# Pooling with the tokens as the held operand, and a modulation set moved one stage forward

## What was changed

- **Pooling.** The tokens are held in TensorE and the weights move: sixteen products of 256 columns (two strips of 64 tokens) instead of 32 of 72 columns. The window means are then two products with a matrix of constants, and the sums on GpSimd are gone.
- **One copy of the tokens.** The input is 512 columns (was 584), turned so that the core's own window comes first; GpSimd copies the own tokens out of it, instead of a transfer.
- **Modulation.** mod2 and mod3 move one place forward, so that the first mixer multiplies 24 tiles of mod1 to mod3 (was 16 of mod1 and mod2), and mod4 is multiplied while the experts are picked, not behind the first expert stage. Four of mod3's tiles stand ahead of the output projection in the ring and four behind it.
- **Projection tiles of the second mixer.** Six of twelve wait until the first expert stage has three tokens to go (was two, with five to go). The third projection takes 32 tokens in four strips (was 34 in two).
- **End.** The last gate row and the own tokens are made as rows during the last expert stage, the sum over experts is kept in four strips, and nothing is turned behind it. The last token's gather is two halves, u and then v.

```diff
-STREAM = (mods(0) + [("kv", 0), ("q1r", 0), ("q0", 0)] + mods(1)[:2] + [("p", 0), ("p", 1)] + mods(1)[2:] + mods(2) + row("wout", "wq0") + mods(3)
-          + mods(4) + row("cout") + mods(5) + row("wq1") + mods(6))
+EARLY = mods(0) + [("kv", 0), ("q1r", 0), ("q0", 0)] + mods(1)[:2] + [("p", 0), ("p", 1)] + mods(1)[2:] + mods(2)
+LATE = mods(4) + row("cout") + mods(5) + row("wq1") + mods(6)
+AHEAD = 4
+STREAM = EARLY + mods(3)[:AHEAD] + row("wout") + mods(3)[AHEAD:] + row("wq0") + LATE
...
+USED = EARLY + mods(3) + row("wout", "wq0") + LATE
...
-CIN_LATE = 2
+CIN_FIRST, CIN_EARLY = 2, 6
...
@@ sync
-            stream("wout")
+            stream("mod3")
             e.dma_start(keys[:], keys_t[0]).then_inc(S["keys_landed"], 16)
-            stream("mod3")
+            stream("mod4", TPW)
...
             for k in range(CIN_TILES):
-                if k == CIN_TILES - CIN_LATE:
-
-                    e.wait_ge(S["combined"], NT - GSLOTS)
+                if k == CIN_FIRST:
+
+                    stream("mod4")
+                if k == CIN_EARLY:
+
+                    e.wait_ge(S["dots"], NT - 3)
                 e.dma_start(big[:, k * TILE:(k + 1) * TILE], cin_t[k]).then_inc(S[f"cin_landed{k // TPW}"], 16)
...
@@ gpsimd
+                    if n == NT + TOK - 1:
+
+                        e.wait_ge(S["halved"], 1)
+                        by_half = uv[layer].rearrange("n (h d) -> (n h) d", h=2)
+                        for h in range(2):
+                            g.indirect_dma_start(ring[slot][:, h * D:(h + 1) * D], None, by_half,
+                                                 bass.IndirectOffsetOnAxis(ap=halves[:, h:h + 1], axis=0))\
+                                .then_inc(S["last_v" if h else f"gathered{slot}"], 16)
+                        continue
...
@@ tensor
-                for o in range(2):
-                    gi = 2 * k + o
-                    for c in range(NC):
-                        ins = mm(PS[:, 0, gi * WIN:(gi + 1) * WIN], w[:, c, o * P:(o + 1) * P], xa[:, c, KV:XA], start=c == 0,
-                                 stop=c == NC - 1)
...
+            for c in range(NC):
+                for k in range(2):
+                    ins = mm(PS[k * WIN:(k + 1) * WIN, 0, 0:CH], xa[:, c, qx], w[k][:, c, :], start=c == 0, stop=c == NC - 1)
...
+            for o in range(2):
+                ins = mm(PS[:, 0, 288 + o * 2 * NT:288 + (o + 1) * 2 * NT], hp[:, o * P:(o + 1) * P],
+                         const("band")[:, o * 2 * NT:(o + 1) * 2 * NT], start=True, stop=True)
...
+            for k in range(3):
+                mod_tile(2, k)
...
-            mod_row(1, 6)
+            mod_row(2, 3)
...
-                mod_tile(2, 2 * j)
-                mod_tile(2, 2 * j + 1)
+                mod_tile(3, 2 * j)
+                mod_tile(3, 2 * j + 1)
...
-            mod_row(3)
-            mod_turn(3)
+            mod_row(4)
+            mod_turn(4)
...
-            for k in range(TPW):
-                mod_tile(4, k)
             e.wait_ge(S["xf"], 2)
             for which in range(3):
...
-                if which == 0:
-                    mod_row(4, TPW)
...
+                for h in range(strips):
+                    ins = mm(PS[rows_ * h:rows_ * h + count, 2, 0:cols], band[:, NT - 1 - t:NT - 1 - t + count],
...
@@ vector
-            copy_half(2, TOK)
-            e.wait_ge(S["rows_turned"], 8)
-            residual(1, TOK, 1, 5, xt[:, :, 0:TOK]).then_inc(S["x_final"], 1)
+            ch(tt(out_rows, PS[:, 2, 0:D // QUARTERS], gate_rows, ALU.mult))
+            tt(out_rows, out_rows, own_rows, ALU.add).then_inc(S["x_final"], 1)
```

More of the change, by code:

```diff
@@ L36 @@
 QS = 64
-WIN = HALO + QS
-XA = KV + WIN
+WIN = QS
 KEYS = 128
@@ L94, with take @@
 PACK = [("c", 2 * NC), ("ident", P), ("modb", LAYERS * MODS * NC), ("norms", 2 * LAYERS * NC), ("qag", QC), ("kvag", KVC),
-        ("qg", 1), ("kg", 1), ("pools", GROUPS), ("cvw", 3 * NC), ("edge", 2), ("inside", WIN), ("cnt", GROUPS * NT),
+        ("qg", 1), ("kg", 1), ("pools", GROUPS), ("cvw", 3 * NC), ("edge", 2), ("band", GROUPS * NT),
         ("pair", 2), ("fold", ROPE), ("half", HALVES), ("first", 2)]
-ROPE_PACK = [("qgr", 1), ("kgr", 1), ("rot", ROPE), ("cosk", T), ("sink", T), ("cosq", QS), ("sinq", QS)]
+ROPE_PACK = [("qgr", 1), ("kgr", 1), ("rot", ROPE), ("cosk", T), ("sink", T)]
 def plan():
-    used, count, order = [(k - SLOTS, None) for k in range(SLOTS)], {}, [0]
-    def take(slots, user):
+    used, count = [(k - SLOTS, None) for k in range(SLOTS)], {}
+    def take(slots, user, when):
         slot = min(slots, key=lambda k: used[k][0])
         before = used[slot][1]
-        used[slot], order[0] = (order[0], user), order[0] + 1
+        used[slot] = (when, user)
         count[slot, user[0]] = fills = count.get((slot, user[0]), 0) + 1
@@ L114, in plan @@
     for layer in range(LAYERS):
-        last = through(("mod3", "mod6")[layer]) - 1
+        last = PLACE[("mod4", "mod6")[layer], TPW * MOD_SETS[(4, 6)[layer]][1] - 1]
         for n in range(n, last + 1):
             slots = range(SLOTS - (GSLOTS if STREAM[n][0] in BESIDE else 0))
-            at_tiles.append(take(slots, ("ring_used", n + 1)))
+            used_at = USED_AT[STREAM[n]]
+            at_tiles.append(take(slots, ("ring_used", used_at + 1), used_at + layer * NT))
         n = last + 1
         for t in range(COUNT[layer]):
-            at_tokens.append(take(range(SLOTS - GSLOTS, SLOTS), ("combined", FIRST[layer] + t + 1)))
+            at_tokens.append(take(range(SLOTS - GSLOTS, SLOTS), ("combined", FIRST[layer] + t + 1), n + layer * NT + t))
     return at_tiles, at_tokens
@@ L144, in through @@
 def through(name):
-    return 1 + max(n for n, tile in enumerate(STREAM) if tile[0] == name)
+    return 1 + max(n for n, tile in enumerate(USED) if tile[0] == name)
 TILE_AT, TOKEN_AT = plan()
@@ L214, in hybrid_kernel @@
         diag = scratch(2 * P, "p (b t) -> p b t", b=2)
-        assert at[0] <= end
-        at[0] = end
+        at[0] = max(at[0], end)
         ckv_sq = scratch(KVC * KV, "p (c t) -> p c t", c=KVC)
@@ L227, in hybrid_kernel @@
         hq_sq = scratch(QC * QS, "p (c t) -> p c t", c=QC)
-        hp = scratch(GROUPS * WIN, "p (g t) -> p g t", g=GROUPS)
-        sums_of = [scratch(GROUPS * WIN, "p (g t) -> p g t", g=GROUPS) for _ in range(len(WINDOWS))]
+        hp = scratch(2 * P)
         pooled = scratch(GROUPS * NT, "p (g t) -> p g t", g=GROUPS)
@@ L352, in send, with stream @@
                 e.dma_start(ring[slot][:, 0:s.shape[1]], s).then_inc(S[f"landed{slot}"], 16)
-            def stream(name):
+            def stream(name, k=None):
                 source = {"kv": win_t[0:1], "q0": win_t[1:2], "p": win_t[2:4], "wout": wout_t, "cout": cout_t,
@@ L359, in stream @@
                     source[f"mod{which}"] = mod_t[first * TPW:(first + rows_) * TPW]
-                while sent[0] < through(name):
+                last = PLACE[name, k] if k is not None else max(n for n, tile in enumerate(STREAM) if tile[0] == name)
+                while sent[0] <= last:
                     n = sent[0]
@@ L421, in _ @@
                 g.tensor_copy(wide_[:].rearrange("p (k n) -> p k n", k=2), const(name).unsqueeze(2).broadcast_to([P, 2, n]))                    .then_inc(S["wide"], 1)
[L424 to L435, removed]
+            for k in range(NC // 2):
+                e.wait_ge(S[f"x_landed{k}"], 16)
+                g.tensor_copy(x[:, 2 * k:2 * k + 2, :], xa[:, 2 * k:2 * k + 2, T + HALO:T + HALO + NT]).then_inc(S["own_copied"], 1)
             for layer in range(LAYERS):
@@ L703, in to_experts @@
                 ins.then_inc(S["rows_out"], 1)
+            def to_experts(layer, k, n):
+                e.wait_ge(S["xf"], k + 1)
+                if layer == 0:
+                    x_to_rows(n)
                 linear(f"wq{layer}", 1, xf, n)
@@ L733, in combine @@
                 e.wait_ge(S["coef"], n + 1)
+                if n == NT + TOK - 1:
+                    e.wait_ge(S["last_v"], 16)
                 band = coef[n % len(coef)]
-                for h in range(2):
-                    ins = mm(PS[64 * h:64 * h + count, 2, :], band[:, NT - 1 - t:NT - 1 - t + count],
-                             ring[TOKEN_AT[n][0]][:, D + h * HALF:D + (h + 1) * HALF], start=t == 0, stop=t == count - 1,
+                strips = strips_of(count)
+                rows_, cols = P // strips, D // strips
+                for h in range(strips):
+                    ins = mm(PS[rows_ * h:rows_ * h + count, 2, 0:cols], band[:, NT - 1 - t:NT - 1 - t + count],
+                             ring[TOKEN_AT[n][0]][:, D + h * cols:D + (h + 1) * cols], start=t == 0, stop=t == count - 1,
                              skip_group_check=True)
@@ L773, in _ @@
                 for k in range(TPW):
-                    ins = product(cin[:, which * TPW + k], k, 4 + which, xf, NT)
-                ins.then_inc(S["cin_out"], 1)
-                if which == 0:
-                    mod_row(4, TPW)
```

(73 more changed lines are left out.)

117 lines of the change are left out of this document (63 added, 54 removed).

## The program it belongs to

```python
def multiscale_pool(h, pool_w, pool_scale):          # layer 0
    ...
    for gi, w in enumerate(POOL_WINDOWS):
        lo = jnp.clip(pos - w // 2, 0, L)
        hi = jnp.clip(pos + w - w // 2, 0, L)
        cnt = (hi - lo).astype(jnp.float32)[None, :, None]
        csg = cs[:, :, gi]
        window_sum = jnp.take(csg, hi, axis=1) - jnp.take(csg, lo, axis=1)
        outs.append(window_sum / cnt - hf[:, :, gi])

def short_conv_mixer(xm, w_in, conv_w, w_out):       # layer 1
    h = xm @ w_in                                    # 1024 -> 3 x 1024
    bg, cg, hv = h[..., :D_CONV], h[..., D_CONV:2 * D_CONV], h[..., 2 * D_CONV:]
    u = cg * hv
    ...
    return (bg * conv) @ w_out

# per layer
mod = (s_c @ mod_w[i] + mod_b[i])                    # six rows of 1024
x = x + mod[2] * y
xf = modulate(rmsnorm(x, norm_ffn[i]), mod[3], mod[4])
x = x + mod[5] * peer_ffn(xf, peer_wq[i], peer_keys[i], peer_u[i], peer_v[i])
# peer_ffn: top 16 of 8 heads; u = u_tab[eid]; a = gelu(xc . u); sum of g * a * v_tab[eid]
```

## Baseline

| | |
|---|---|
| median of three runs | 536.63 us |
| profiled execution, its own time | 538.83 us |
| its span (slowest core) | 537.0 us, the eight cores 521.6 to 537.0 us |
| busy: TensorE, VectorE, ScalarE, GpSimd | 395.1, 189.3, 93.4, 70.9 us |
| moved by DMA | 160.64 MB, mean 299 GB/s |
| gathers (q0) and plain transfers (q1) | 69.21 MB and 91.12 MB |
| DMA busy, in tenths, 40 slices of 13.4 us | 8999998634089999999999999999999299999992 |
| granted TensorE clock, mean | 0.744 |

### One profiled run, no edit

The page is one execution under the profiler, slowest core; times in us unless marked ns, Lnnn a source line. Parts: engine busy times, 40 slices in busy tenths (PEclk is TensorE's granted clock), DMA queues, the critical chain, the costliest instruction groups (busy, mean ns, idle before and its releaser), DMA issues.

```text
span 537.0 us, 4989 instructions; the slowest of 8 cores (521.6 to 537.0 us)
## 1 busy us (share of the span) xinstructions
PE 395.1 (74%) x1862; PEld 146.1 (27%) x1862; DVE 189.3 (35%) x485; ACT 93.4 (17%) x240; POOL 70.9 (13%) x95
## 2 busy tenths in 40 slices
PE   3768999998798684354788776379977357867785
PEld 1203488632253231011212111022343111211121
DVE  0334120224110334434537553120223665534443
ACT  3300100131312121003111311111002113111111
POOL 3000001100000003011323231000000222322320
PEclk9956975996598798555857587559988757577857
DMA  8999998634089999999999999999999299999992
GB/s 224 343 335 336 340 337 270 223 128 186 0 266 319 369 315 332 348 336 353 341 323 330 319 341 329 349 343 349 334 342 357 76 319 317 342 339 337 345 392 82
DMA packets 23864, 160.64 MB, mean 299 GB/s; under 512 B 3584, under 2 KB 3712, under 8 KB 4896
## 3 DMA queue, kind: packets, MB, share of 16 engines
q1 hardware_dynamic: 14336, 91.12, 50.0%
q0 software_dynamic: 9504, 69.21, 38.1%
HBM read 160.19 MB, written 0.13 MB: 299 GB/s over the span
## 4 chain that ended last, share of the span: by engine, by line
PE 43%; DMA 35%; issue 11%; DVE 6%; ACT 2%; SPq 1%; POOL 0%; DVEq 0%; POOLq 0%; ACTq 0%
DMA ring<-uv,index 29%; PE PS L493 8%; PE PS L736 6%; PE PS L472 6%; DMA ring<-mod_t 6%; PE PS L539 3%; DVE ring L1215 3%; PE PS L587 3%; PE PS L727 2%; PE PS L601 2%; PE PS L623 1%; PE PS L647 1%; PE PS L646 1%; PE PS L666 1%; SPq L352 1%
## 5 line engine op out<-in xcount | busy, mean ns | idle before, releaser
L736 PE MATMUL PS<-ring,coef 128*34 128x512 f32 (+1 forms) x264 | 103.7, 877 | 91.7 <-ACT coef L945 90.6
L1215 DVE CUSTOM_DVE_ANT_0 ring<-ring,PS 128x1024 f32<-128x1024 f32 x66 | 80.6, 1221 | 129.8 <-DMA ring<-uv,index 99.0
L446 POOL DMA_INDIRECT ring<-uv,index x66 | 62.8, 951 | 362.2 <-DVE index L1165 210.7
L727 PE MATMUL PS<-x_rows,pick_row 98*128 98x512 f32 x132 | 65.1, 588 | 0.0
L472 PE MATMUL PS<-ring,scol 128*32 128x512 f32 (+1 forms) x448 | 56.0, 628 | 9.3 <-DMA ring<-mod_t 9.2
L727 PEld LDWEIGHTS PS<-x_rows,pick_row 98*128 98x128 f32 x132 | 27.1, 255 | 83.2 <-issue 69.8
L941 ACT ACTIVATE gelus<-dots 128x1 f32<-128x1 f32 x66 | 13.4, 203 | 198.9 <-DVE dots L1215 198.9
L736 PEld LDWEIGHTS PS<-ring,coef 128*34 128x34 f32 (+1 forms) x264 | 11.6, 131 | 131.0 <-ACT coef L945 124.4
L472 PEld LDWEIGHTS PS<-ring,scol 128*32 128x32 f32 x448 | 13.0, 118 | 41.0 <-DMA ring<-mod_t 19.4
L493 PE MATMUL PS<-big,xf 128*34 128x512 f32 x96 | 21.0, 593 | 0.0
L945 ACT ACTIVATE coef<-gelus,gateT 128x1 f32<-128x1 f32 x66 | 19.5, 295 | 2.4 <-ACT gelus L941 0.3
(11 more groups left out here) (223 smaller groups left out, 354.2 us busy)
## 6 DMA issues: line engine op xcount, KB each, us to landing
ring<-mod_t SPq DMA_DIRECT2D x48, 1024.0 KB, 15.6
big<-cin_t SPq DMA_DIRECT2D x12, 1024.0 KB, 35.9
ring<-wq_t SPq DMA_DIRECT2D x8, 1024.0 KB, 11.8
ring<-win_t SPq DMA_DIRECT2D x4, 1024.0 KB, 32.6
ring<-wout_t SPq DMA_DIRECT2D x4, 1024.0 KB, 6.6
ring<-cout_t SPq DMA_DIRECT2D x4, 1024.0 KB, 18.7
big<-xa_in SPq DMA_DIRECT2D x4, 584.0 KB, 9.7
big<-qb_w SPq DMA_DIRECT2D x1, 1152.0 KB, 33.2
```

What stands on the lines that cost most here:

```text
L446: g.indirect_dma_start(ring[slot][:], None, uv[layer], bass.IndirectOffsetOnAxis(ap=index[:, group, col:col + 1], axis=0))\
L727: ins = mm(PS[:, 4 + 2 * (n % 2) + k, :], pick_row[:, t:t + 1].broadcast_to([64 + NT, P]), x_rows[:, k * 512:(k + 1) * 512], start=True, s ...
L736: ins = mm(PS[64 * h:64 * h + count, 2, :], band[:, NT - 1 - t:NT - 1 - t + count], ring[TOKEN_AT[n][0]][:, D + h * HALF:D + (h + 1) * HAL ...
L1215: v_.tensor_tensor_reduce(out=first, in0=first, in1=PS[:, b:b + 2, :].rearrange("p b t -> p (b t)"), scale=1.0, scalar=0.0, op0=ALU.mult, ...
```

## Expected

The prediction took the stream from memory to bound the kernel: 536.6 us less 25 for the eight tiles, 5 for the hole behind the first expert stage and 2.5 for the end made 504 us, range 494 to 517.

## Measured

Change in run time: -5.8%.

The changed kernel takes 504.77 us (median of four runs, 503.24 to 505.64) against 536.06 us for the kernel before beside it: a ratio of 0.9418, with a 95% interval of 0.9375 to 0.9460. The forecast was 504 us with a range of 494 to 517.

A forecast was written before the change was run, and what follows sets the result against it.

The forecast's parts named there:

- Eight tiles at 337 GB/s are 25 us, and the gap behind shrinks by 5: 8.4 MB pass through the first mixer's hole, taking 25 us off later stages; the hole behind the first expert stage shrinks 5.
- mere relief for that stage: First expert stage: six projection tiles held back, so it loses company and gets some 20 to 25 us shorter.
- Behind it TensorE loses eight modulation tiles, 9.8 us: Behind the first expert stage: TensorE work of 6.18 + 3.57 us goes; the stage should then wait for its weights.
- What the narrower third projection gives: Behind the first expert stage: the narrower third projection and the moved row work give TensorE some 4 us.
- The first mixer comes out even, 8 us against 8: First mixer: eight more tiles cost TensorE about 8 us; token-stationary pooling gives back about 8 of its 13.86.
- The end gives about 2.5 us: End of the kernel: gates and tokens ready as rows and half a gather on the last token give about 2.5 us.
- The feared end, 545 us: Strongest way to slower: eight tiles at low clock, late modulation and held projection tiles; 545 us, chance of slower 0.02.

## Review

### Why the prediction was right, and which of its terms were not

**The main cause.** The kernel is bound by its stream from memory, at 334 to 345 GB/s in the windows of 19 us and more in which it is full (DMA share 1.00), and the gain is a gap closed: in the second half of the first mixer the DMA engines were busy 0.46 of 67 us before and 0.86 after, and the rate rose from 160 to 280 GB/s, 8.0 MB more. Those bytes no longer stand in the later stages. By medians over the cores, the first expert stage went from 142.8 to 125.3 us and the stage behind it from 74.6 to 64.0, 28.1 of the 34.2 us that the span lost; the end gave 3.7. The mixer's median is as long as before (155.8 and 155.6 us).

With the modulation sets and the rule for the projection tiles put back, and all else kept, the kernel took 528.1 us on a chip where the one before takes 545.27 (0.9715), and both stages were long again, 144.9 and 72.0 us. The other way round, with only the order and the rule changed on the old kernel, it took 520.66 us where the one before takes 546.38 (0.9525). So of the 5.8 percent the ordering is between half, by what its loss costs, and four fifths, by what it gives alone; the rest is pooling, tokens, third projection and end together.

**"Eight tiles at 337 GB/s are 25 us, and the gap behind shrinks by 5."** Right in sum: 30 forecast, 28.1 measured over the two stages. The first expert stage gave 17.5 where 20 to 25 were forecast, and the stage behind it 10.6. The Trainium skill puts the limit of memory bandwidth per core near 358 GB/s (DMA: Bandwidth & Descriptors, Specifications); the traces agree for those windows, which stay below it, but single slices of 13.4 us in the page before read 369 and 392 GB/s.

**What the prediction didn't see: the gain needs the held tiles.** It took the six projection tiles held back until late in the first expert stage as mere relief for that stage, and an expectation drawn from it said that holding only two would change little, as the bytes are the same. With two held the kernel took 522.38 us where the one before takes 545.27 (0.9552 against 0.9418 for the whole), the first expert stage was back at 144.2 us, and 10 us of gap opened behind it: DMA share 0.48 for 20 us. The move takes eight tiles out of the ring's traffic behind the first expert stage. What is left there soon fills the ring, and then the stream stops while TensorE works on projection tiles in a buffer of their own. Only transfers that need no ring buffer can fill that time. In numbers, the two stages together took 216.9 us in the old order, 205.9 with the sets moved and two tiles held, and 190.8 with six held (in a kernel that had only the pooling's products in their old form), all on one chip: 11.0 us for the move, 15.1 for the four tiles more. In the old order, six held with four modulation tiles sent in their place won nothing (218.1 us). Whether six held without that exchange would do something there was not tried.

**"Behind it TensorE loses eight modulation tiles, 9.8 us."** It was told as a gain of that stage but kept out of the sum, and that was right. With the sets put back and these products cut to 16 of 512 columns the kernel took 532.47 us (0.9785), and the stage 73.2 us against 72.0 with all of them. It waited for bytes. (What the narrower third projection gives, also told there, wasn't tried by itself.)

**"The first mixer comes out even, 8 us against 8."** Even it was, but both sides were too large where the clock held, and that they met was in part luck. Before, the pooling's products took 7.37 us on the five cores whose granted clock was 1.00, and 13.93 us on the three where it was 0.50; the 13.86 us that the prediction started from are those of the slowest core, one of the three. The new products take 3.67 us at 1.00, so they save 3.7 us there, not 8. The eight tiles more cost less than 8 as well: with the new pooling, the mixer's median was 152.0 us in the old order and 155.6 in the new one, 3.6 us. With the old pooling the new order cost 0.8 us between cores at 1.00 and 2.2 between cores at 0.50; by the medians over all cores it looks like 10.9 us (155.8 to 166.7), as five cores were at 0.50 there and three before.

The end of a core's mixer goes far more with the clock. With the old products it came at 154.6 to 161.9 us on the ten cores of three kernels that had them at 1.00, and at 164.6 to 176.0 us on the fourteen at 0.50; the kernel's time is that of its slowest core. With the new products none of 48 cores had 0.50 all through them. The Trainium skill names this very exchange, a moving side of 64 swapped with the held one and put in two column strips (TensorEngine Tiling (Array Packing), When to Use Tiling). The trace agrees, and shows where it comes from: at clock 1.00, in two kernels that differ in nothing else, the products went from 7.30 to 3.67 us and their weight loads from 7.23 to 2.28.

**"The end gives about 2.5 us."** It gave 3.7: 6.9 us from the last product to the end before, 3.2 after. How much of it is the halved gather was not tried by itself.

**The feared end, 545 us,** with late last tiles of modulation and late projection tiles, didn't come. The longest waits of TensorE for bytes between the expert stages of the changed kernel, before the first gather of the second, are 1.2 to 1.7 us (us of idle in brackets):

```profile
364.65 1.07 PE L487 MATMUL PS<-ring,scol 128*32 128x256 f32 x16 [1.17 <-DMA ring<-mod_t]
...
390.96 1.07 PE L487 MATMUL PS<-ring,scol 128*32 128x256 f32 x16 [1.68 <-DMA ring<-mod_t]
```

The split stays coarse in one point: the intervals of the ratios are one to three per cent wide, and the kernels ran on three chips, so that the share of pooling, tokens, third projection and end (0.011 by the first chip's ratio against the ordering alone, 0.023 to 0.030 by the others) stays loose. The stages that the ordering shortens are surer than the ratios, but they come from one profiled execution of each kernel.

### What to carry to other kernels

When transfers set the time, list the stretches in which the DMA engines are idle and ask for each what stops the queue; bytes moved into such a stretch can be worth nearly their full transfer time later on (28.1 us here, where the transfer time and the gap behind made 30), and an exchange of tiles where the stream is already full won nothing. When they leave a stage, look for the gap that opens there: a ring that is full because its consumer is busy with something else stops the whole queue, and transfers with a buffer of their own are what can be sent meanwhile. TensorE work inside such a stretch isn't free: it frees the buffers, so make it short before more of it is put there. And when a median over cores jumps, look at the cores one by one, with the granted clock beside each: a jump of 10.9 us here was mostly three cores at the low clock in one kernel and five in the other.

### What the hardware showed unexpectedly

The same products of the old pooling took 13.8 us on one core and 7.3 us on another of the same run, at granted clocks of 0.50 and 1.00. In the three kernels that have them, three, five and six of eight cores were at 0.50 all through; in the six profiles with the shorter new products, none of 48. What decides which cores fall is not shown.

The mixers of those two cores ended at 176.0 and 156.2 us, and the products are 6.5 of these 19.8 us; behind them the granted clock was 0.77 on the one and 0.93 on the other. In the changed kernel too, the two slowest mixers (163.8 and 164.5 us, the others 151.8 to 156.5) are those of two neighbouring cores with 0.78 behind these products, where the others had 0.89 to 0.93. The slowest core of the changed kernel ends 7.5 us behind the median, and it is 8.9 us behind at the end of its mixer.

The second expert stage of the slowest core ran at a granted clock of 0.52 after, against 0.69 before (0.50 or 0.51 against 0.68 to 0.75 on cores 0, 5 and 7), though TensorE was busy for less of it, 70.34 us against 75.30, and the stage was as long (105.1 and 105.5 us, medians). So the lower clock cost nothing there; the gathers set the pace in both, at a DMA share of 0.96 before and 0.93 after.
